# Two reorderings on the tensor engine in a two-layer attention and mixture-of-experts kernel

**Profile.** One profiled execution on the slowest core, in us unless ns is written; L12 is line 12 of the kernel. 1 busy time (PEld: TensorE's weight loads), 2 busy tenths in 40 slices (PEclk: granted clock), 3 DMA queues, 4 the chain that ended last, 5 costly groups with the idle time before them and its releaser, 6 DMA issues.

```text
span 701.5 us, 11586 instructions
## 1 busy us (share of the span) xinstructions
PE 638.7 (91%) x5153; PEld 382.6 (55%) x5153; DVE 234.0 (33%) x509; ACT 130.5 (19%) x287; POOL 46.5 (7%) x72
## 2 busy tenths in 40 slices
PE   7999999999999969969899999999999996678686
PEld 6645775567555646635378544645665552534433
DVE  2138772163333223213145701312723332123022
ACT  2155661111001100100122412222221100001001
POOL 1153000000000000000020600000000000000000
PEclk9999999999999988989999999999999998899899
DMA  9900775657999999999994506559599999999996
GB/s 351 394 31 1 299 302 210 271 205 318 433 434 427 428 429 429 427 434 420 426 433 187 240 0 240 240 223 376 240 377 433 438 423 431 423 430 438 423 423 261
DMA packets 13414, 234.08 MB, mean 334 GB/s; under 512 B 1712, under 2 KB 2864, under 8 KB 3760
## 3 DMA queue, kind: packets, MB, share of 16 engines
q1 hardware_dynamic: 12944, 233.09, 79.2%
q10 hardware_dynamic: 416, 0.18, 0.1%
HBM read 232.22 MB, written 1.05 MB: 333 GB/s over the span
## 4 chain that ended last, share of the span: by engine, by line
PE 68%; DMA 27%; DVE 2%; issue 1%; ACT 1%; SPq 0%; POOL 0%; DVEq 0%
DMA mem<-in_experts 26%; PE ps L1036 10%; PE ps L723 8%; PE ps L1248 8%; PE ps L787 7%; PE ps L1050 5%; PE ps L874 4%; PE ps L1077 4%; PE ps L1239 4%; PE ps L824 3%; PE ps L780 2%; PE ps L814 1%; DMA mem<-in_mla_w_in 1%; PE ps L894 1%; PE ps L907 1%
## 5 line engine op out<-in xcount | busy, mean ns | idle before, releaser
L1036 PE MATMUL ps<-mem,hT 128*32 128x256 f32 x1824 | 113.2, 402 | 30.5 <-DMA mem<-in_experts 30.4
L1036 PEld LDWEIGHTS ps<-mem,hT 128*32 128x32 f32 x1824 | 61.1, 116 | 82.9 <-DMA mem<-in_experts 36.7
L787 PE MATMUL ps<-mem,rows 128*128 128x128 f32 x512 | 70.7, 299 | 6.8 <-issue 5.5
L787 PEld LDWEIGHTS ps<-mem,rows 128*128 128x128 f32 x512 | 65.9, 210 | 11.8 <-issue 10.3
L1050 PE MATMUL ps<-mem 128*32 128x512 f32 x464 | 54.0, 604 | 5.1 <-DMA mem<-in_experts 3.1
L723 PE MATMUL ps<-mem,hT 128*128 128x512 f32 x128 | 57.3, 598 | 1.1 <-ACT hT L1596 1.1
L1969 DVE TENSOR_TENSOR rows<-rows,ps 128x512 f32<-128x512 f32 x60 | 40.7, 687 | 50.0 <-PE ps L1077 49.7
L1077 PE MATMUL ps<-hT,mem 128*128 128x512 f32 x120 | 56.0, 608 | 0.3 <-ACT hT L1521 0.3
L1248 PE MATMUL ps<-mem,hT 128*128 128x512 f32 x128 | 55.8, 594 | 0.0
L1513 ACT ACTIVATE mem<-ps 128x256 f32<-128x256 f32 x16 | 9.9, 616 | 214.9 <-PE ps L1036 214.9
L1959 DVE TENSOR_TENSOR mem<-mem,ps 128x256 f32<-128x256 f32 x16 | 9.7, 608 | 113.6 <-ACT mem L1513 113.6
(11 more groups left out here) (334 smaller groups left out, 686.3 us busy)
## 6 DMA issues: line engine op xcount, KB each, us to landing
mem<-in_experts SPq DMA_DIRECT2D x31, 4096.0 KB, 32.9
mem<-in_experts SPq DMA_DIRECT2D x25, 2048.0 KB, 22.6
rows<-in_experts SPq DMA_DIRECT2D x9, 2048.0 KB, 29.9
mem<-in_gla_parts SPq DMA_DIRECT2D x3, 4096.0 KB, 27.6
mem<-in_mla_o SPq DMA_DIRECT2D x1, 4096.0 KB, 30.1
mem<-in_gla_parts SPq DMA_DIRECT2D x2, 2048.0 KB, 47.2
mem<-in_mla_w_in SPq DMA_DIRECT2D x2, 1344.0 KB, 9.4
mem<-in_mla_uq SPq DMA_DIRECT2D x1, 2304.0 KB, 15.7
```

The costliest lines, as they stand in the source:

```text
L787: mm = pe.matmul(spot(k), xn[:, i, k, :], Sg[:, i, :], start=first and k % HK == 0, stop=not first, skip_group_check=True)
L1036: mm = pe.matmul(ps[32 * j:32 * j + 32, 2, m * FE:(m + 1) * FE], xe[:, k, 32 * j:32 * j + 32], w[:, j, c * FE:(c + 1) * FE], start=k == 0 ...
```

**Starting point.**

| what | us |
|---|---|
| median of 3 runs | 703.88 |
| all three runs | 703.88, 709.01, 702.45 |
| the profiled execution | 703.28 |
| its span in the trace | 701.5 |
| PE busy | 638.7 (91% of the span) |
| DVE, ACT, POOL busy | 234.0, 130.5, 46.5 |
| mean granted TensorE clock | 0.966 of full |
| read from HBM | 232.22 MB, 333 GB/s over the span |

**Computes.**

```python
for i in range(DEPTH):                       # DEPTH = 2
    hn = rms_norm(h, norm_mix[i])
    h = h + (mla_mixer if i == 0 else gla_mixer)(hn, ...)
    h = h + hier_moe(rms_norm(h, norm_ffn[i]), ...)
# end of mla_mixer
    o = block_causal_attention(q, k, v)
    return o.reshape(B, L, MLA_HEADS * MLA_V) @ w_o
# start of gla_mixer
    z = h @ w_in                             # h is already normalised
    q, k, v, g_lr, r = jnp.split(z, ...)
    log_a = jax.nn.log_sigmoid((g_lr @ w_gate_up + b_gate).astype(f32)) / GLA_TAU
```

**Modification.** Two things are moved; no arithmetic is added or taken out.

In the first layer, the first four steps (k = 0 to 3) of the first output product are issued ahead of the meta tokens' product. They wait for `o_copied` 4 only. The meta tokens' product with its wait for `o_copied` 8 follows, and then the other four steps. The small sum over the meta tokens stands behind those, ahead of the second product.

In the second layer, the job ("q", 1) moves ahead of ("s", 0). ACT and DVE take the results out under the new job numbers; on DVE the order is the same as before.

```diff
-    JOBS = [("lr", 0, "dve", 5), ("q", 0, "dve", 7), ("s", 0, "act", 6)] + [("q", n, "dve", n - 1) for n in range(1, GH)]
+    JOBS = [("lr", 0, "dve", 5), ("q", 0, "dve", 7), ("q", 1, "dve", 0), ("s", 0, "act", 6)] + [("q", n, "dve", n - 1) for n in range(2, GH)]
...
+    SPREAD = 3
...
+        def out_product(l, w, i, b, k):
+
+            return pe.matmul(ps[:, OUT[l][2 * i + b], :], hT[:, k, META + i * P:META + (i + 1) * P],
+                             w[:, k, b * 512:(b + 1) * 512], start=k == 0, stop=k == KD - 1)
...
                     for k in range(KD):
-                        if (l, i, b, k) == (0, 0, 0, 4):
+                        if (l, i, b) == (0, 0, 0) and k < HK:
+                            continue
+                        if (l, i, b, k) == (0, 0, 1, 0):
                             pe.wait_ge(meta_squared, 1)
                             quads_summed(7, 0).then_inc(quad_done, 1)
...
-                        mm = pe.matmul(ps[:, OUT[l][2 * i + b], :], hT[:, k, META + i * P:META + (i + 1) * P],
-                                       w[:, k, b * 512:(b + 1) * 512], start=k == 0, stop=k == KD - 1)
+                        mm = out_product(l, w, i, b, k)
...
             pe.wait_ge(w_out, 16)
+            pe.wait_ge(o_copied, HK)
+            for k in range(HK):
+                out_product(0, wmo, 0, 0, k)
             pe.wait_ge(o_copied, HEADS // 2)
             meta_product(4, oT, range(KD), wmo, D // 4).then_inc(out_done, 4)
...
-            evac(2)
+            evac(SPREAD)
...
-            for j in (0, 1, *range(3, 10)):
+            for j in (*range(SPREAD), *range(SPREAD + 1, 10)):
```

**Forecast.** The prediction took PE to bound the mixers and to start the DMA-bound expert stages; two terms of 1.0 us gave 703.3 − 2.0 = 701.3 us, range 699.6 to 703.9.

**Effect.** Change in run time: -0.48%.

The changed kernel takes 701.50 us (median of 20 runs, 698.97 to 704.96) against 703.99 us (20 runs, 701.69 to 709.01). The ratio of the runs is 0.9952, 95% interval 0.9937 to 0.9968. So it is faster, by less than 1%. The time lies 0.2 us from the 701.3 us forecast. The gain is another matter: the two medians are 2.5 us apart and the ratio gives 3.4 us (704 times 0.0048), with an interval of 2.3 to 4.4 us, where the sum had 2.0. That excess is what the later experiments are about. The profiled execution took 701.38 us, 1.9 us less than that of before.

The account below looks back on a forecast made before the run.

Parts of the forecast that it names:

- the sum: Gains in both layers together: 1.0 + 1.0 = 2.0 us, bounds 1.6 and 2.4 us.
- The rival by which the transfers take back layer 0's microsecond: Layer 0's gain ends at 166 us because loads were issued at fixed times; 702.3 us, chance 0.13.
- The first part: First mixer's output product: PE's 1.07 us wait before the meta tokens' product goes; 1.0 us, bounds 0.8 and 1.2.
- The meta tokens' sum: End of first mixer: `meta_squared` comes later, about 120.1 us, but PE needs it at about 122.3, covered by 2.2 us.
- The second part: Second mixer: PE's 0.94 us wait for the diagonals before job "s" goes; 1.0 us, between 0.8 and 1.2.
- Spread: Second mixer: `spread` reaches DVE at 365.3 us instead of 362.9; DVE has room for three results in place of two.
- The tables' wait: Second mixer's gate: tables land 1.8 us early; rival has them later than 371.8 us, giving 702.3 us, chance 0.05.
- one half-clock stretch fewer: Rival: the stretch at 152 us isn't granted half clock, 1.5 us more gained, 699.8 us; chance 0.15.
- the stretch at 152 us: Half clock ahead of layer 0's experts, costing 1.19 + 0.36 and about 0.1 = 1.7 us.
- The slower rival: Half-clock stretches grow before layer 0's experts and begin in layer 1, up to 1.7 us each; 704.7 us, chance 0.10.

Follow-up runs that it names:

- e1: The kernel before with only the four output-product steps of the first layer moved ahead; 702.61 us, ratio 0.9971 to before.
- e6: The changed kernel with 18 unread transposes added on PE inside layer 0's expert stage (third group); 702.59 us, ratio 0.9981 to before.
- e3: The changed kernel again without edits, timed beside the kernel before; 701.70 us, ratio 0.9956 to before.
- e5: The changed kernel with 18 unread transposes added on PE ahead of layer 0's meta tokens' product; 703.32 us, ratio 0.9986 to before.
- e9: The changed kernel with two more PE idle times of the second mixer filled, same edit as e4; 698.73 us, ratio 0.9912 to before.
- e2: The kernel before with only the second layer's job ("q", 1) moved ahead of ("s", 0); 703.48 us, ratio 0.9962 to before.
- e7: The kernel before, order untouched, with 8 and 7 unread transposes in the two idle times; 704.75 us, ratio 1.0004 to before.
- e8: The changed kernel once more without edits, timed beside the kernel before; 702.37 us, ratio 0.9960 to before.
- e10: The kernel of e9 with 8 unread transposes between the halves of layer 0's late routing product; 698.45 us, ratio 0.9919 to before.
- e4: The changed kernel with two more PE idle times of the second mixer filled; 699.51 us, ratio 0.9916 to before.

**Why the prediction was right.**

**What bounds the kernel.** Right, and shown by two experiments: e1's 0.99 us at the end of the output product are 0.97 us at the end of the layer, and e6's 2.0 us inside the full queue are none. The rival by which the transfers take back layer 0's microsecond is out. One thing the prediction's picture of a DMA-bound stage up to 352 us leaves out: the last microseconds of the layer are PE's again. Windows at the end of layer 0, of before and, below it, of e3:

```profile
344.00:348.00 4.00, 4.00 (x17) 1.47 (x10) 0.00 (x0) 0.59 (x1) 0.00 (x0) 0.57 1.02 434
```

```profile
344.00:348.00 4.00, 3.56 (x27) 1.40 (x23) 1.37 (x2) 0.59 (x1) 0.00 (x0) 1.00 0.98 418
```

In the five profiles with a half-clock stretch there (before, changed, e1, e5, e9) the way from the experts' first reading to the tables takes 188.6 to 188.8 us, in the seven without it 187.6 to 187.8. Half clock in the middle of the stage makes no such difference: e2 was granted a mean of 0.83 from 250 to 290 us and e3 0.91, and their stages are 187.65 and 187.75 us long. So PE work lost at that place costs about 1.0 us, though DMA stands at 1.02 and 0.98 beside it.

**The first part, 1.0 us.** The wait is gone, and the term measured 0.95 to 0.99 us. Its parts can now be read. The idle 1.07 us went. The added seam costs 0.19 us: a run of eight records with a seam behind it takes 115.38 − 111.75 = 3.63 us, against 8 times the 0.43 us spacing = 3.44. And 0.07 us come on top, because in a stream of work a record starts that much ahead of the modelled end of the one before, and behind a wait it doesn't. 1.07 − 0.19 + 0.07 = 0.95. The meta tokens' product itself is no faster: from its start to the next one it is 3.59 us both times. The meta tokens' sum was covered, as worked out: `meta_squared` at about 120.2 us, asked for at 122.6.

**The second part, 1.0 us.** The mechanism was right and the term a little small, at the upper end of its bounds of 0.8 and 1.2: 1.22 us in e2, and from the first head's queries (354.74 and 355.49) to the gate, 16.16 against 17.37 us, 1.21 in the changed kernel. What was missing is what a wait costs beyond the idle time shown. Job "s" took 1.03 us from its start to its modelled end when it stood behind the wait. Behind other work it puts 0.77 us between the modelled end before it and its own. That 0.26 us comes on top of the 0.94. Of it, 0.16 is the early start of a record in a stream (363.04 against 363.20 us), which the prediction had read as 0.07 to 0.17, and 0.1 is the job: from its start to the next one it is 0.85 in place of 0.96 us.

**Spread and tables.** DVE had the result of "s" at 364.42 us (365.3 less the microsecond gained) and caught up within one query product. The tables' wait stayed away.

**The sum.** 0.95 + 1.21 is 2.2 us, and of this the profiled execution kept 1.9: between the output product's 0.89 us and the end of layer 0, 0.15 us was lost (350.99 to 350.25 us for the tables' issue). At equal clock, three measurements give 2.0, 2.1 and 2.4 us. The forecast of 2.0 us holds for the change itself. That the median of 701.50 us lies 0.2 us from the forecast is luck in part: the forecast started from a profiled execution 0.7 us below the median of before, 703.99, and the measured gain in medians was 0.5 us above the sum. The two errors nearly cancel. And the remark that this case can't tell less than 1% from no change was too careful: with 20 runs each the interval of the ratio, 0.9937 to 0.9968, lies clear of 1.

**The excess in the raw ratio.** The raw means of the 44 and 87 runs are 3.0 us apart, and 0.0023 of mean clock at 4.0 us per 0.01 make 0.9 us of it. The rival "one half-clock stretch fewer" described a gain of this kind, at 1.5 us. But that the change brings it isn't shown: the mean clocks came out at 0.9682, 0.9678 and 0.9659, the difference to before lies about three standard errors from nothing, and taking the same idle time away with dummies (e7) gave no higher clock. One thing speaks for it: the stretch behind 150 us stands in all three profiles with the old end of the first mixer (before, e2, e7), twice as the longer one, and in three of the nine with the new end (changed, e1, e9). The mean clocks, 0.9651 over 111 runs and 0.9672 over 99, go the same way. But this grouping was made after the fact, and three profiles are few. Whether the new order meets fewer half-clock stretches, or whether the runs of before were unlucky, stays open.

**The price of the half clock.** The prediction worked out 1.7 us for the stretch at 152 us; between the two issues of SP it is 1.58 us (14.02 against 12.44 us, from the changed kernel and e5, and 14.01 in before). Its "about 0.1" for the six transposes was too much: they take 0.81 us in before and 0.80 in e3, which ran at full clock there. The slower rival did not come true on average, but its price was set too low: in e2 and e7 the same way takes 16.6 us, so the longer stretch costs 4.2 us, 2.6 more than the short one.

**What to carry to other kernels.**

A wait of PE for another engine's last small step can be filled with work that needs only earlier steps, and this is worth the idle time in a stage where PE sets the time; ask first what the stage behind it starts from, since here a full queue of transfers passed on what reached its start and swallowed what happened in its middle, and the last microseconds of the stage were PE's again. The new seam between product shapes cost 0.19 us here, and the two waits cost 0.07 and 0.26 us more than the idle time that the trace shows. With gains this small, list the granted clock of every run and compare at equal clock.

**What the runs showed of the hardware that was not expected.**

The same routing work behind 150 us ran at full clock in e3 to e6, e8 and e10, at 1.2 GHz for a short stretch in the profiles of before, changed, e1 and e9, and for one three times as long in e2 and e7. PE was busy there all the time (4.00 of 4 us from 152 to 156 us, before). The shorter one cost 1.6 us, the longer one 4.2. Another such place is the very start of the input projection at 11 us, at half clock in e2, e3, e4 and e6 and not in the others: by 75 us these were 1.5 to 1.8 us later. A third is the end of layer 0 at 344 us, in before, changed, e1, e5 and e9, at 1.0 us. The Trainium skill ("TensorE: Matmul & The Clock Gate", the part on the clock gate) has the watching of PE's activity run freely against the kernel's start; the profiles agree, since identical code came out both ways (at 152 us the changed kernel at half clock, and e3 and e8, the same kernel, at full clock). That something in the execution, and not in the code, moves a 700 us kernel by up to 8 us (the 87 runs of before went from 701.0 to 709.7 us, with mean clocks of 0.954 to 0.973) was more than I had allowed for in the range.
